# The conditioning row spread on TensorE, and the first products of a decoder layer begun without the low half of h

## The diff under test

c comes in as one row of 4 KB in place of 128 equal rows (512 KB), and its DMA is issued ahead of the constants. Two TensorE products with a row of ones spread it over the 128 partitions, into two PSUM banks, and ScalarE takes silu from there, in two halves. In the first step of chunk 0 the four products that read h_hi come first and the two that read h_lo last, with a wait of their own. On VectorE the low half of h for k = 0 is written ahead of the scale tile of k = 1, and no longer behind it.

```diff
+        c_row = place("c_row", [1, D], at=scaled_at)
+        one_row = place("one_row", [1, P], at=scaled_at + 8192)
...
+            sp.dma_start(c_row[:, :], c_rows).then_inc(c_in, 16)
             sp.dma_start(const_sb[:, :], consts).then_inc(const_in, 16)
-            sp.dma_start(c_wide[:, :], c_rows).then_inc(c_in, 16)
...
+                def part_high_first(c, k):
+
+                    cols = [slice((gu * KD + k) * P, (gu * KD + k + 1) * P) for gu in range(2)]
+                    pe.wait_ge(first_h, 2 * k + 1)
+                    pe.wait_ge(first_lo[c], k + 1)
+                    for gu in range(2):
+                        dst = bank[first_banks[c][gu]][:, :]
+                        nc.tensor.matmul(dst, first_w_hi[c][:, cols[gu]], h_hi[:, k, :], start=True, stop=False)
+                        nc.tensor.matmul(dst, first_w_lo[c][:, cols[gu]], h_hi[:, k, :], start=False, stop=False)
+                    pe.wait_ge(h_ready, k + 1)
+                    for gu in range(2):
+                        nc.tensor.matmul(bank[first_banks[c][gu]][:, :], first_w_hi[c][:, cols[gu]], h_lo[:, k, :],
+                                         start=False, stop=False)
...
                     turned(0)
                     turned(1)
-                    part(0, 0)
+                    part_high_first(0, 0)
                     part(1, 0)
...
+            pe.wait_ge(c_in, 16)
+            pe.wait_ge(one_row_ready, 1)
+            for half in range(2):
+                nc.tensor.matmul(bank[half][:, :], one_row[:, :], c_row[:, S * half:S * half + S], start=True, stop=True)\
+                    .then_inc(c_spread, 1)
...
-            act.wait_ge(c_in, 16)
-            nc.scalar.activation(c_wide[:, :], c_wide[:, :], ACT.Silu).then_inc(c_ready, 1)
+            for half in range(2):
+                act.wait_ge(c_spread, half + 1)
+                nc.scalar.activation(c_wide[:, S * half:S * half + S], bank[half][:, :], ACT.Silu).then_inc(c_ready, 1)
...
                 low_part(0, 0)
                 low_part(1, 0)
+                first_low(0)
                 scale_tile(1)
-                first_low(0)
                 shift_tile(1)
...
+            nc.vector.memset(one_row[:, :], 1.0).then_inc(one_row_ready, 1)
...
-            dve.wait_ge(c_ready, 1)
+            dve.wait_ge(c_ready, 2)
...
-        "c_rows": np.broadcast_to(np.asarray(c), (P, D)),
+        "c_rows": np.asarray(c).reshape(1, D),
```

More of the change, by code:

```diff
@@ L204, in program @@
         c_in = sem("c_in")
+        one_row_ready = sem("one_row_ready")
+        c_spread = sem("c_spread")
         x_in = [sem(f"x_in{t}") for t in range(TOK)]
```

## The computation

```python
c_act = jax.nn.silu(c)                                  # c: (1, 1024)
mod = (c_act @ w_ada[l] + b_ada[l]).reshape(B, 3, 3, D)  # w_ada: (1024, 9216)
h = modulate(rms_norm(x, norm_ffn1[l]), mod[:, 0, 0], mod[:, 0, 1])   # x: (1, 512, 1024)
x = x + 0.5 * mod[:, 0, 2][:, None, :] * swiglu(h, w_ffn1_in[l], w_ffn1_out[l])
...   # mixer, then the second half-FFN
```

## Where the time went without the edit

| what | before |
|---|---|
| time, median of 3 | 1080.08 us (1080.05 to 1080.58) |
| the profiled execution | 1080.13 us, span 1078.3 us |
| TensorE busy | 1047.6 us, 97% of the span |
| VectorE busy | 533.2 us, 49% |
| ScalarE busy | 370.4 us, 34% |
| TensorE in the chain that ended last | 87% of the span |
| granted TensorE clock | 0.997 of full speed |
| first 30 us of the span: moved by DMA | 10.72 MB, some 390 to 420 GB/s from 6 us on |
| const_sb<-consts, issue to landing | 112.0 KB, 2.1 us |
| c_wide<-c_rows, issue to landing | 512.0 KB, 4.3 us |
| TensorE waits from 27 to 200 us | none listed |

### One profiled run, no edit

One profiled execution on the slowest core, in us unless ns is written; L12 is line 12 of the kernel. 1 busy time (PEld: TensorE's weight loads), 2 busy tenths in 40 slices (PEclk: granted clock), 3 DMA queues, 4 the chain that ended last, 5 costly groups with the idle time before them and its releaser, 6 DMA issues.

```text
span 1078.3 us, 13108 instructions
## 1 busy us (share of the span) xinstructions
PE 1047.6 (97%) x5086; PEld 882.5 (82%) x5086; DVE 533.2 (49%) x719; ACT 370.4 (34%) x520; POOL 71.6 (7%) x56
## 2 busy tenths in 40 slices
PE   3999999999999999998999999999999999999998
PEld 2888888888888899896888887898888888888887
DVE  5765555554663274677565455474232333322221
ACT  6643232323222143574544443333232323222211
POOL 0000000000000100851000004200000000000000
PEclk9999999999999999998999999999999999999999
DMA  9864545454763322221121122322323232222322
GB/s 353 302 242 179 202 187 197 193 186 167 248 234 123 123 82 101 71 97 60 40 78 40 77 78 79 118 79 79 117 78 117 78 115 79 92 81 85 103 88 97
DMA packets 28878, 138.62 MB, mean 129 GB/s; under 512 B 3248, under 2 KB 3504, under 8 KB 21168
## 3 DMA queue, kind: packets, MB, share of 16 engines
q1 hardware_dynamic: 28848, 138.23, 36.0%
HBM read 136.12 MB, written 2.10 MB: 128 GB/s over the span
## 4 chain that ended last, share of the span: by engine, by line
PE 87%; DVE 5%; POOL 3%; ACT 2%; issue 1%; DMA 1%; SPq 1%; DVEq 0%; POOLq 0%; ACTq 0%
PE bank L450 28%; PE bank L451 28%; PE bank L452 27%; PE bank L794 2%; POOL window L1957 1%; DMA ada_first<-w_ada 1%; PE bank L810 1%; DVE qk_tok L1548 1%; POOL u_pad L1963 1%; DVE w_lo L1300 1%; POOL window L1962 1%; PE bank L776 1%; ACT w_hi L894 1%; POOL h L1986 0%; DVE mvar L1654 0%
## 5 line engine op out<-in xcount | busy, mean ns | idle before, releaser
L450 PE MATMUL bank<-h_hi,w_hi 128*128 128x512 f32 (+1 forms) x976 | 373.3, 382 | 3.7 <-DVE h_lo L1495 2.8
L451 PE MATMUL bank<-h_hi,w_lo 128*128 128x512 f32 (+1 forms) x976 | 370.6, 380 | 0.0
L452 PE MATMUL bank<-h_lo,w_hi 128*128 128x512 f32 (+1 forms) x976 | 370.3, 379 | 0.0
L1300 DVE TENSOR_TENSOR w_lo<-w_raw,w_hi 128x2048 fp32r<-128x2048 f32 (+3 forms) x93 | 190.6, 2049 | 155.3 <-ACT w_hi L894 155.3
L450 PEld LDWEIGHTS bank<-h_hi,w_hi 128*128 128x128 f32 x976 | 184.1, 189 | 41.0 <-DVE h_lo L1495 3.2
L452 PEld LDWEIGHTS bank<-h_lo,w_hi 128*128 128x128 f32 x976 | 184.0, 189 | 34.9
L451 PEld LDWEIGHTS bank<-h_hi,w_lo 128*128 128x128 f32 x976 | 184.1, 189 | 33.6
L894 ACT ACTIVATE w_hi<-w_raw 128x2048 fp32r<-128x2048 f32 (+3 forms) x93 | 159.0, 1710 | 119.4 <-PE bank L452 75.9
L450 PE MATMUL bank<-act_hi,w_hi 128*128 128x512 f32 (+1 forms) x374 | 141.1, 377 | 0.0
L452 PE MATMUL bank<-act_lo,w_hi 128*128 128x512 f32 (+1 forms) x374 | 140.8, 377 | 0.0
L451 PE MATMUL bank<-act_hi,w_lo 128*128 128x512 f32 (+1 forms) x374 | 140.8, 376 | 0.0
(11 more groups left out here) (191 smaller groups left out, 915.5 us busy)
## 6 DMA issues: line engine op xcount, KB each, us to landing
w_raw<-w_ffn_in SPq DMA_DIRECT2D x41, 1024.0 KB, 4.8
ada_raw<-w_ada SPq DMA_DIRECT2D x56, 512.0 KB, 5.4
w_raw<-w_ffn_out SPq DMA_DIRECT2D x32, 704.0 KB, 4.0
w_raw<-w_mix SPq DMA_DIRECT2D x19, 1024.0 KB, 4.8
ada_first<-w_ada SPq DMA_DIRECT2D x16, 512.0 KB, 12.7
w_raw<-w_ffn_in SPq DMA_DIRECT2D x6, 512.0 KB, 12.7
w_raw<-w_mix SPq DMA_DIRECT2D x3, 896.0 KB, 4.6
x_tok<-x_rows SPq DMA_DIRECT2D x4, 512.0 KB, 6.7
```

What stands on the lines that cost most here:

```text
L450: nc.tensor.matmul(dst, a_hi, b_hi, start=start, stop=False)
L451: nc.tensor.matmul(dst, a_lo, b_hi, start=False, stop=False)
L452: return nc.tensor.matmul(dst, a_hi, b_lo, start=False, stop=stop)
L1300: nc.vector.tensor_tensor(w_lo[slot][:, 0:size], w_raw[slot][:, 0:size], w_hi[slot][:, 0:size].bitcast(F32), ALU.subtract).then_inc(lo_don ...
```

## Timing with the edit

New time over old: 0.9981, so close to no change.

With the change the kernel takes 1078.56 us (median of 17, 1077.54 to 1079.68) against 1080.42 us before (median of 17 taken beside it). The ratio is 0.9981, with a 95% interval of 0.9973 to 0.9988: faster by 1.9 us, between 1.3 and 2.9. The profiled execution has a span of 1077.4 us, against 1078.3.

What follows compares the result with a forecast made beforehand. The time was taken as set by when TensorE's first product starts and how far the supply of h and low halves follows. The start gained 3.6 us, supply capped it at 3.25: 1080.1 - 3.2 = 1076.9 us, range 1075.9 to 1078.1.

Steps and rivals of the forecast that it cites:

- the 2.5 us from the high half: First products on TensorE: h_hi is ready at 18.26 us, so products needing it alone could start 2.5 us earlier.
- another 1.1 us from the c row: Start of the kernel: 508 KB leave the DMA queue, later tiles land about 1.25 us earlier, statistics and VectorE's list about 1.1.
- the upper end of its estimate: Spreading of c on TensorE: two plain products at the low clock, estimated at 0.9 to 1.7 us each.
- slow spreading products and statistics that do not move: Start of the kernel, the less favourable case: a gain of 2.1 us, giving 1078.0 us.
- supply is the ceiling: VectorE's low halves in the k steps: TensorE gets ahead by at most 1.1 + 2.15 = 3.25 us.
- The slower ending: TensorE stops several times in the k steps, some 25 more products run slow, 5 us: 1081.9 us; chance of slower 0.02.
- nothing later gives it back: After the k steps the rest is TensorE's run, so the whole head start of 3.2 us stays to the end.

## Review

### Why the prediction was half right

The forecast was 1076.9 us, a gain of 3.2 us with a range up to 1078.1; measured were 1078.56 us and a gain of 1.9 us (ratio 0.9981, 0.9973 to 0.9988). The direction and the mechanism held; the size did not, and the time lies above the range. 0.34 us of the distance is only the base: the kernel before had 1080.08 us when the forecast was made and 1080.42 beside the change. The gain alone is still below the least that the range allowed, 2.0 us. By the ratio it is 0.19%, so it fell within the 0.2% to which the prediction gave a chance of 0.15.

**Main cause of the gain: the new order, not the lighter load of c.** Before, the first product waited until 20.78 us for h_lo of k = 0, which VectorE wrote behind a scale tile whose DMA came late. With the order alone changed, the kernel took 1078.26 us against 1080.55 (ratio 0.9978, 0.9969 to 0.9987), as much as the whole change. With the c row alone it took 1080.71 us against 1080.55 (1.0001, 0.9992 to 1.0010). Putting back the old order on TensorE alone left 1.3 us of gain in the median, and on VectorE alone 1.05; at equal granted clock they left 1.8 and 2.1 us. So either half alone brings most of it.

**Right: the 2.5 us from the high half.** The prediction said that products that need only h_hi could start 2.5 us earlier with nothing else moved. With the order alone the first one started at 18.34 us, 2.44 us earlier; with the whole change at 18.16.

**Wrong: another 1.1 us from the c row, at the first product and all along VectorE's list.** This is the step that failed. The prediction took every tile behind c to land 1.25 us earlier, since one row of c replaces 128. The first x tile did (5.96 us in place of 7.20). The first weight tile, at 13.74 us against 13.68, and the scale tile of k = 1, at 18.82 against 18.89 with the c row alone, did not: the DMA ran at 246 to 336 GB/s between 10.5 and 12.5 us, where it had run at about 400. The spreading took the upper end of its estimate, 1.7 us a product, so that silu ended at 6.62 us against 6.55. The statistics came 0.70 us earlier, but ScalarE then stood for the first two weight tiles before it could go on, and h_hi of k = 0 came 0.15 us earlier. VectorE, which now wrote h_lo of k = 0 first, waited for ScalarE until 18.81 us, as it had waited for the scale tile until 18.89, and h_lo of k = 2 was written at 28.15 us against 28.23. VectorE's list advanced by 0.1 us, where 1.1 had been put into the sum. Single profiles scatter about this: in the four other kernels with the c row whose start was not delayed the first weight tile was there between 13.05 and 14.18 us and h_lo of k = 2 between 27.68 and 28.56, so 0.55 us earlier at best. The prediction had worked out this case too, as slow spreading products and statistics that do not move, with a gain of 2.1 us and 1078.0 us; it put its number on the other one.

**Right: supply is the ceiling; its size was carried too high by the same 1.1 us.** The prediction said that TensorE can be ahead by the advance of VectorE's list plus its slack, the time between a low half's end and its first use, which it read at k = 5 as 2.15 us. Before, the turned tile of k = 4 stood 6.26 us behind the start of h_lo of k = 2; in three kernels in which TensorE waited for VectorE it stood 4.29 us behind. So the slack was 6.26 - 4.29 = 1.97 us in these earlier steps. With 0.08 us of advance the ceiling is 2.05 us, not 3.25. With TensorE at its high clock from the first product (18 idle products in the gap ahead) the kernel took 1078.08 us against 1080.29, a gain of 2.2 us (ratio 0.9979, 0.9970 to 0.9988), and TensorE waited 0.2, 0.6 and 0.3 us for low halves. That is the shown reason why 3.2 us were out of reach. The ceiling itself is read from single profiles and is not sharp: at a granted clock of 0.997 this kernel's six executions have a median of 1077.63 us against 1080.16, a gain of 2.5.

**Missed: part of the early start was spent at the low clock.** The sum let the first 12 products take as long as before. They took 5.29 us instead of 4.58, since the pace rose from 0.43 to 0.23 us a product only 0.7 us earlier while the start moved by 2.62. In the profiled execution this alone brought the head start from 2.62 to 1.91 us, and the slow transposes right behind to 1.76, just under the ceiling. So there TensorE did not wait for low halves: the low clock at the start, and not the supply, was the limit that it met. The slower ending that the prediction named, a clock that stays low through several stops, did not happen; after the rise the pace stayed at 0.23 us up to 60 us.

**Missed: "nothing later gives it back".** In the profiled execution with the change 1.76 us of head start were there at 387 us and 0.9 at the end. Behind a stop of 0.9 us TensorE fell to the low level there, from 389.0 to 392.4 us (granted clock 0.62 over 388 to 392 us); in the profile of the kernel before the same stop came without a fall (1.00). Other executions of the kernel before have the whole-span clock that goes with such a fall (0.995 in 26 of 48), so it does not need the change. But a clock of 0.994, which goes with a fall twice as long, is found in 12 of 61 executions of the five kernels whose products start earlier, and in none of 64 of the others (the kernel before, the c row alone, and 60 idle products that delay the start). Whether the earlier start brings it about was not tested and stays open.

**The sum with measured terms**: 2.62 us of earlier start, less 0.71 and 0.15 at the low clock, is 1.76 us; 1.75 are left at the first act_hi. The median of the executions says 1.9, and some 2.3 at equal granted clock. That the first of these agrees with the head start is in part luck, since the median mixes executions with and without the later fall of the clock.

### What to carry to other kernels

When a matmul run starts early, look for the second limit at once: measure for each step how long before its use the supply was ready, and subtract. The smallest of these slacks, plus what the supplier itself gains, is the most that any earlier start can bring. And bytes taken out at the head of a DMA queue are not yet an earlier landing at its tail: check the tile on which the next engine waits, not the first one. Where the effect is 2 us in 1080, compare executions with the same granted clock: here the executions of the kernel before at 0.997 and at 0.995 stand 0.8 to 1.0 us apart.

### What the hardware showed that was not expected

- A plain f32 product of a 1x128 row with 512 columns took 1.70 us at the low level (the two halves of silu start at 4.32 and 6.02 us), against 0.43 us for an fp32r product of the same width: four times. The Trainium skill, "FP8 and Floating Point Precision", section "TensorE Precision Notes", says that true FP32 takes four passes through the array; this trace agrees (1.70 against 4 x 0.43 us). In a kernel with 60 idle f32 products of 128 columns ahead of the first turned tile, these ran from 6.0 to 22.4 us, 0.27 us each on average.
- The pace of the products rose 3.6 us after the first one in the kernel before and with the c row alone, 2.7 us after it with the new order and no c row, and with VectorE's new order but the products' old one, 5.5 us after it with the whole change, and some 5.9 us after it with the products' new order but VectorE's old one. In absolute time that is 21.0 to 24.4 us, in no order that goes with the spreading products (22.0 to 24.3 us with them, 21.0 and 24.4 without) or with the start of the first product. The Trainium skill, "TensorE: Matmul & The Clock Gate", Part 1, says that the number of slow matmuls differs from one execution of the same kernel to the next; no kernel was profiled twice here, so that isn't shown, but it would fit that one profile of a kernel gave a head start of 1.86 us (VectorE's new order, the products' old one) where its median gain was 1.3; the fall of the clock near 389 us, which that profile does not have, would fit it as well.
- The granted clock can fall behind a short stop in one execution and not in another. After the stop of 0.9 us near 387 us (389 before and with the c row alone, 395 in the kernel with 60 idle products) five of eight profiles show it (0.60 to 0.73 over 388 to 392 us), and three don't. In the kernel before the whole-span clock is 0.997 in 22 executions and 0.995 in 26, with medians 0.8 to 1.0 us apart.
- The dip of the DMA rate at 10.5 to 12.5 us is in five of the six profiles of kernels with the c row (lowest slices 242 to 279 GB/s) and in neither of the two without it; the sixth, with the products' new order but VectorE's old one, falls only to 352 there, after a dip to 246 between 7.5 and 8 us. Its cause was not tested and stays open.
